# First projection in chunks of 1, 1, 2 and 4 blocks, and a new order of the middle of a decoder layer

### What is the reference?

```python
proj = h @ w_in                                   # 1024 x 3080
q_a, k_a, v_a, x_m, v_m, o_m, gates = jnp.split(proj, SPLIT_POINTS, axis=-1)
attn = _dilated_attention(q_a, k_a, v_a)          # softmax over the keys that the three patterns see
mlstm = _mlstm_mixer(x_m, v_m, o_m, gates, conv_w, conv_b, w_mq, w_mk, b_igate, b_fgate, mh_norm_g)
h = _layer_norm(ALPHA * h + concat([attn, mlstm]) @ w_out, ln1_g, ln1_b)
# expert mixer: 16 best of 128 x 128 product keys per head and token
u = w_down[ib]; a = gelu(einsum('tkd,td->tk', u, xb)) * gate
out = einsum('tk,tkd->td', a, w_up[ib])
h = _layer_norm(ALPHA * h + out, ln2_g, ln2_b)
```

### What does the change do?

The first projection's x and weights are loaded in four chunks of 1, 1, 2 and 4 blocks in place of three of 2, 2 and 4, and split in five steps each. TensorE takes the first half of values 0 before scores 2 and 3, then the gate rows, then its second half, then the turns; the turns 2 and 3 come ahead of values 1 and 2. The four score tiles each have a buffer. ScalarE makes the high parts of KA 2 and 3 after the gates' copies, and spreads those of XT; VectorE runs all four convolutions before the low parts of KA 2 and 3, interleaves masks and counts, and makes the low parts of XT later. The loads of ln1 also wait for the decay arguments.

```diff
-CHUNKS = ((0, 2), (2, 4), (4, 8))
-X_STEPS = ((0, 2), (2, 4), (4, 6), (6, 8))
-W_STEPS = ((0, 1), (1, 2), (2, 4), (4, 6), (6, 8))
+CHUNKS = ((0, 1), (1, 2), (2, 4), (4, 8))
+STEPS = ((0, 1, 0), (1, 2, 1), (2, 4, 2), (4, 6, 3), (6, 8, 3))
...
-        sw = [sb(mix_scope, f"sw{i}", [P, S]) for i in range(2)]
+        sw = [sb(mix_scope, f"sw{i}", [P, KEYS]) for i in range(PAIRS)]
...
             sp.wait_ge(p_ready, PAIRS)
+            sp.wait_ge(decay_args, 1)
...
             scores(0)
             scores(1)
-            values(0)
-            turn_weights(0)
-            turn_weights(1)
+            values(0, range(HALF_K))
             scores(2)
             scores(3)
             pe.wait_ge(mq_copied, 1)
...
             ins.then_inc(turned_rows, 1)
-            values(1)
+            values(0, range(HALF_K, KD))
+            turn_weights(0)
+            turn_weights(1)
...
             ins.then_inc(st_done, 1)
-            values(2)
             turn_weights(2)
             turn_weights(3)
+            values(1)
+            values(2)
...
-            z_bank_free = [(va_copied, 2), (va_copied, KC), (pT_copied, 3), (pT_copied, PAIRS)]
+            z_bank_free = [(va_copied, 2), (va_copied, KC), (pT_copied, PAIRS), (pT_copied, PAIRS)]
...
-            high_x(*X_STEPS[0])
-            high_xm(*W_STEPS[0])
-            for x_step, w_step in zip(X_STEPS[1:], W_STEPS[2:]):
-                if x_step == X_STEPS[1]:
-                    high_xm(*W_STEPS[1])
-                high_x(*x_step)
-                high_xm(*w_step)
...
+            for k0, k1, chunk in STEPS:
+                piece, j = k0 // HALF_K, slice(k0 % HALF_K, k0 % HALF_K + k1 - k0)
+                act.wait_ge(x_in[chunk], 16)
                 run(x_hi[:, k0:k1, :], x_raw[:, k0:k1, :], ACT.Copy).then_inc(x_hi_ready, 1)
...
+                act.wait_ge(xm_w_in[chunk], 16)
                 run(hi[piece][:, j, :], raw[piece][:, j, :], ACT.Copy).then_inc(xm_w_hi_ready, 1)
...
-            high_part(KA, 2)
-            high_part(KA, 3)
             act.wait_ge(gates_done, 1)
...
             silu_tanh(0)
             silu_tanh(1)
+            high_part(KA, 2)
+            high_part(KA, 3)
...
             silu_tanh(2)
             silu_tanh(3)
+            high_part(XT, 0)
...
-            for i in range(SUBS):
-                high_part(XT, i)
+            high_part(XT, 1)
             high_part(VA, 0)
             high_part(VA, 1)
+            high_part(XT, 2)
             for j in range(PAIRS):
                 copy_keys(j)
...
             exp_weights(0)
+            exp_weights(1)
+            high_part(XT, 3)
             high_part(VA, 2)
-            exp_weights(1)
             high_part(VA, 3)
-            copy_turned(0)
-            copy_values(0)
-            copy_turned(1)
+            exp_weights(2)
             act.wait_ge(mk_done, 1)
...
-            exp_weights(2)
             exp_weights(3)
+            copy_values(0)
+            copy_turned(0)
+            copy_turned(1)
...
-            convolve(0)
-            convolve(1)
+            for h in range(MH):
+                convolve(h)
             low_part(KA, 2)
             low_part(KA, 3)
-            convolve(2)
-            convolve(3)
...
             mask_scores(0)
             mask_scores(1)
+            count_weights(0)
+            mask_scores(2)
+            count_weights(1)
+            mask_scores(3)
             low_part(VA, 2)
-            count_weights(0)
             low_part(VA, 3)
-            count_weights(1)
-            low_part(XT, 0)
-            low_part(XT, 1)
-            mask_scores(2)
-            mask_scores(3)
+            count_weights(2)
+            count_weights(3)
...
-            count_weights(2)
-            count_weights(3)
-            low_part(XT, 2)
-            low_part(XT, 3)
-
+            low_part(XT, 0)
+            low_part(XT, 1)
             dve.wait_ge(decay_ready, 1)
             dve.wait_ge(st_done, 1)
...
+            low_part(XT, 2)
+            low_part(XT, 3)
```

More of the change, by code:

```diff
@@ L420, in need_weights, with tall @@
                     pe.wait_ge(w_lo_ready[seg], k // 2 + 1)
-            def tall(o, seg, tokens, signal):
-                for k in range(KD):
+            def tall(o, seg, tokens, ks, signal):
+                for k in ks:
                     need_weights(seg, k)
@@ L427, in tall @@
                                 True, k == 0, k == KD - 1)
-                ins.then_inc(signal, 1)
+                if k == KD - 1:
+                    ins.then_inc(signal, 1)
             pe.wait_ge(zeroed, 1)
@@ L435, in _ @@
             for k in range(KD):
-                x_nth, w_nth = k // 2 + 1, k + 1 if k < 2 else k // 2 + 2
+                nth = k + 1 if k < 2 else k // 2 + 2
                 for wi, xi in ((0, 0), (0, 1), (1, 0)):
-                    if k % 2 == 0 and not wi:
-                        pe.wait_ge(x_lo_ready if xi else x_hi_ready, x_nth)
+                    if (k < 2 or k % 2 == 0) and not wi:
+                        pe.wait_ge(x_lo_ready if xi else x_hi_ready, nth)
                     if (k < 2 or k % 2 == 0) and not xi:
-                        pe.wait_ge(xm_w_lo_ready if wi else xm_w_hi_ready, w_nth)
+                        pe.wait_ge(xm_w_lo_ready if wi else xm_w_hi_ready, nth)
                     for h in range(MH):
@@ L515, in turn_weights, with values @@
                 for c in range(KC):
-                    ins = nc.tensor.transpose(o[:, c * P:(c + 1) * P], sw[p % 2][:, c * P:(c + 1) * P], ident)
+                    ins = nc.tensor.transpose(o[:, c * P:(c + 1) * P], sw[p][:, c * P:(c + 1) * P], ident)
                 ins.then_inc(pT_done, 1)
-            def values(c):
+            def values(c, ks=range(KD)):
                 if c < 2:
@@ L523, in values @@
                     pe.wait_ge(va_copied, 1)
-                tall(pb[c % 2][:], VA, slice((c + 1) * P, (c + 2) * P), va_done)
+                tall(pb[c % 2][:], VA, slice((c + 1) * P, (c + 2) * P), ks, va_done)
             def both_sides(bank, cols, stationary, moving):
@@ L758, in dep @@
                 act.wait_ge(act_step, steps[0])
-            def high_x(k0, k1):
-                act.wait_ge(x_in[min(k0 // 2, 2)], 16)
+            for k0, k1, chunk in STEPS:
+                piece, j = k0 // HALF_K, slice(k0 % HALF_K, k0 % HALF_K + k1 - k0)
+                act.wait_ge(x_in[chunk], 16)
                 run(x_hi[:, k0:k1, :], x_raw[:, k0:k1, :], ACT.Copy).then_inc(x_hi_ready, 1)
-            def high_xm(k0, k1):
-                piece, j = k0 // HALF_K, slice(k0 % HALF_K, k0 % HALF_K + k1 - k0)
-                act.wait_ge(xm_w_in[min(k0 // 2, 2)], 16)
+                act.wait_ge(xm_w_in[chunk], 16)
                 run(hi[piece][:, j, :], raw[piece][:, j, :], ACT.Copy).then_inc(xm_w_hi_ready, 1)
-            high_x(*X_STEPS[0])
-            high_xm(*W_STEPS[0])
-            for x_step, w_step in zip(X_STEPS[1:], W_STEPS[2:]):
-                if x_step == X_STEPS[1]:
-                    high_xm(*W_STEPS[1])
-                high_x(*x_step)
-                high_xm(*w_step)
             def high_part(seg, i):
@@ L839, in exp_weights @@
                 act.wait_ge(s_read, p + 1)
-                run(sw[p % 2][:, 0:KEYS], sw[p % 2][:, 0:KEYS], ACT.Exp, scale=-1.0, bias=negmax[:, p:p + 1]).then_inc(e_done, 1)
+                run(sw[p][:], sw[p][:], ACT.Exp, scale=-1.0, bias=negmax[:, p:p + 1]).then_inc(e_done, 1)
             def copy_turned(p):
@@ L880, in _ @@
             ins.then_inc(decay_ready, 1)
-            copy_values(1)
+            copy_turned(2)
+            copy_turned(3)
             run(lsd[:, 0:1], one, ACT.Sqrt)
@@ L884, in _ @@
             high_weights(1)
-            copy_turned(2)
-            copy_turned(3)
+            copy_values(1)
             copy_values(2)
@@ L973, in low_x @@
             def low_x(n):
-                k0, k1 = X_STEPS[n]
+                k0, k1, _ = STEPS[n]
                 dve.wait_ge(x_hi_ready, n + 1)
@@ L979, in low_xm @@
             def low_xm(n):
-                k0, k1 = W_STEPS[n]
+                k0, k1, _ = STEPS[n]
                 piece, j = k0 // HALF_K, slice(k0 % HALF_K, k0 % HALF_K + k1 - k0)
@@ L984, in low_xm @@
                                 ALU.subtract).then_inc(xm_w_lo_ready, 1)
[L986 to L989, removed]
+            for n in range(len(STEPS)):
                 low_x(n)
-                low_xm(n + 1)
+                low_xm(n)
             dve.wait_ge(wg_hi_ready, 1)
@@ L1037, in mask_scores @@
                     dve.wait_ge(mask_in, 16)
-                if p >= 2:
-                    dve.wait_ge(pT_done, p - 1)
-                v.tensor_tensor_reduce(out=sw[p % 2][:, 0:KEYS], in0=qb[1 + p % 2][:, 0:KEYS], in1=attn_bias,
+                v.tensor_tensor_reduce(out=sw[p][:], in0=qb[1 + p % 2][:, 0:KEYS], in1=attn_bias,
                                        scale=-float(AE) ** -0.5, scalar=-LOWEST, op0=ALU.add, op1=ALU.min,
@@ L1046, in count_weights @@
```

(5 more changed lines are left out.)

### Where does the old version spend its time?

The page is one execution under the profiler, slowest core; times in us unless marked ns, Lnnn a source line. Parts: engine busy times, 40 slices in busy tenths (PEclk is TensorE's granted clock), DMA queues, the critical chain, the costliest instruction groups (busy, mean ns, idle before and its releaser), DMA issues.

```text
span 343.9 us, 4224 instructions; the slowest of 8 cores (340.8 to 343.9 us)
## 1 busy us (share of the span) xinstructions
PE 244.7 (71%) x1577; PEld 134.3 (39%) x1577; DVE 207.0 (60%) x542; ACT 87.8 (26%) x187; POOL 70.1 (20%) x72
## 2 busy tenths in 40 slices
PE   7999999599999994544675564857446556666563
PEld 5787698378997473411131310315001111111010
DVE  1544595878302349499696679453687755545454
ACT  3435579634221030531004100041000040000011
POOL 1000000000000007151433322432514254333000
PEclk9999999989999997695669956787955656555556
DMA  7999865953999987999999999999999999999960
GB/s 199 314 311 332 290 227 169 278 212 80 273 318 343 316 248 218 311 326 330 344 337 346 340 346 335 345 323 316 344 342 337 348 342 338 350 337 342 303 235 31
DMA packets 14772, 101.25 MB, mean 294 GB/s; under 512 B 1820, under 2 KB 2332, under 8 KB 4128
## 3 DMA queue, kind: packets, MB, share of 16 engines
q0 software_dynamic: 9360, 67.11, 57.9%
q1 hardware_dynamic: 5392, 33.88, 31.4%
HBM read 100.72 MB, written 0.26 MB: 294 GB/s over the span
## 4 chain that ended last, share of the span: by engine, by line
DMA 42%; PE 34%; DVE 10%; issue 8%; ACT 4%; POOL 0%; SPq 0%; DVEq 0%; ACTq 0%; POOLq 0%
DMA tile<-in_experts,eidx 38%; PE proj L411 8%; PE proj L735 7%; PE proj L443 6%; PE small L679 3%; DMA raw_even<-in_w_in 3%; PE small L629 2%; DMA raw_even<-in_w_xm 2%; DVE lo_even L999 2%; DVE xd L1264 2%; DVE cy L1006 1%; PE proj L679 1%; PE small L700 1%; PE small L603 1%; ACT hi_even L783 1%
## 5 line engine op out<-in xcount | busy, mean ns | idle before, releaser
L735 PE MATMUL proj<-tile,adiag 128*64 128x512 f32 x256 | 102.6, 916 | 76.8 <-DVE adiag L1272 76.7
L1311 POOL DMA_INDIRECT tile<-in_experts,eidx x63 | 67.2, 1066 | 243.0 <-DVE eidx L1195 128.1
L1264 DVE CUSTOM_DVE_ANT_0 xd<-tile,h 128x1024 f32<-128x1024 f32 x64 | 78.5, 1226 | 47.4 <-DMA tile<-in_experts,eidx 43.3
L735 PEld LDWEIGHTS proj<-tile,adiag 128*64 128x64 f32 x256 | 18.6, 183 | 155.6 <-DVE adiag L1272 149.7
L942 ACT ACTIVATE gel<-dots 128x1 f32<-128x1 f32 x64 | 12.6, 202 | 134.5 <-DVE dots L1264 134.5
L1272 DVE TENSOR_SCALAR adiag<-cst,gel,gate 128x64 f32<-128x64 f32 x64 | 22.7, 357 | 14.6 <-ACT gel L942 14.3
L999 DVE TENSOR_TENSOR lo_even<-raw_even,hi_even 128x1024 fp32r<-128x1024 f32 x8 | 9.5, 1222 | 16.4 <-ACT hi_even L783 16.4
L411 PE MATMUL proj<-hi_even,x_hi 128*128 128x512 f32 x24 | 10.7, 444 | 2.8 <-DVE lo_even L999 2.8
L783 ACT ACTIVATE hi_even<-raw_even 128x1024 fp32r<-128x1024 f32 x8 | 8.1, 1044 | 12.1 <-DMA raw_even<-in_w_in 12.1
L411 PE MATMUL proj<-x_hi,hi_even 128*128 128x384 f32 x32 | 10.9, 340 | 0.0
L411 PE MATMUL proj<-x_lo,hi_even 128*128 128x384 f32 x32 | 10.7, 335 | 0.0
(11 more groups left out here) (230 smaller groups left out, 388.9 us busy)
## 6 DMA issues: line engine op xcount, KB each, us to landing
raw_even<-in_w_in SPq DMA_DIRECT2D x4, 1024.0 KB, 7.7
raw_odd<-in_w_in SPq DMA_DIRECT2D x2, 1024.0 KB, 17.4
w_om<-in_w_in SPq DMA_DIRECT2D x2, 1024.0 KB, 13.0
raw_odd<-in_x_rows SPq DMA_DIRECT2D x2, 1024.0 KB, 9.2
wo_a<-in_w_out SPq DMA_DIRECT2D x1, 2048.0 KB, 13.8
w_vm<-in_w_in SPq DMA_DIRECT2D x1, 2048.0 KB, 10.5
wo_m<-in_w_out SPq DMA_DIRECT2D x1, 2048.0 KB, 11.7
wq_first<-in_w_query SPq DMA_DIRECT2D x1, 2048.0 KB, 17.4
```

The lines of the kernel that those rows point to most:

```text
L735: ins = mm(acc_bank[i * T:(i + 1) * T, :], adiag[n % DIAGS][:], tile[n % SLOTS][:, 1, i * W:(i + 1) * W], start=False, stop=n == TILES - 1)
L1264: v.tensor_tensor_reduce(out=xd[:], in0=tile[n % SLOTS][:, 0, :], in1=h1[:], scale=1.0, scalar=0.0, op0=ALU.mult, op1=ALU.add, accum_out=d ...
L1311: nc.gpsimd.indirect_dma_start(tile[n % SLOTS][:].rearrange("p a d -> p (a d)"), None, experts, bass.IndirectOffsetOnAxis(eidx[:, n // TOP ...
```

### What were the times without the change?

| | |
|---|---|
| time, median of 3 (lowest to highest) | 358.45 us (346.44 to 360.01) |
| the profiled execution's own time | 345.71 us |
| its span on the slowest core, core 7 | 343.9 us (cores 340.8 to 343.9) |
| busy: TensorE, VectorE, ScalarE | 244.7, 207.0, 87.8 us |
| chain of waits: DMA, TensorE, VectorE, issue, ScalarE | 42%, 34%, 10%, 8%, 4% |
| DMA | 101.25 MB, 294 GB/s over the span |
| granted TensorE clock, mean, core 7 | 0.793 |

### Faster or slower?

Change in run time: +2.2%.

| | before | changed |
|---|---|---|
| times, us | 346.44, 346.93, 358.45, 360.01 | 353.04, 354.78, 354.87, 355.00 |
| median | 352.69 | 354.82 |
| ratio, 95% interval | | 1.022 (1.017 to 1.028) |
| span of the profiled execution | 343.9 | 353.2 |

By it the change is slower by 2.2%. The view of the cores, for the changed kernel, already tells that the cores did not fare alike: they differ by 19 us, with the granted clock.

A forecast was written before the change was run, and what follows sets the result against it. Before the gathers, TensorE fed through ScalarE and VectorE splits was the bound; from about 150 us, DMA. Start 1.0 plus middle 4.5, less 0.7 for small waits, gave 4.8 us gained: 341.8 us, range 337.5 to 355.0.

The forecast's parts named there:

- the clock of the short executions before: Whole kernel: the 4.8 us gain was counted from the profiled 345.71 us and lowest timed 346.44 us, giving 341.8 us.
- new small waits: Unplaced deduction: 0.7 us taken off the summed gain of 5.5 us, leaving 4.8 us.
- a one-block start: First projection: a one-block first chunk lets TensorE begin some 2 us sooner, of which 1.0 us was taken as gain.
- The bound of 1.2 us: First projection: last weight chunk split by 18.85 us, TensorE there at 20.08, so at most 1.2 us survive.
- the new middle: Value, key and score work before the mixed products: reordering fills TensorE's waits, counted at 4.5 us.
- the wait for the keys' copies: Middle: TensorE waits 1.58 us while ScalarE makes other high parts first; 1.2 us counted as won.
- the wait for the third value piece: Middle: TensorE stands 2.78 us for its low part; counted as 2.8 us less 1 us left.
- matmuls at a higher clock: Middle: after a shorter pause matmuls run at the full clock or nearer to it, counted at 1.5 us.
- the strongest danger: Middle: VectorE's masks and counts delay mixed products, TensorE's clock falls, 3 us lost, 349.5 us; no separate chance given.
- nothing is lost on the way to the gathers: Expert gathers: DMA is 99% busy from about 150 us, so earlier gains should move the gathers forward whole.

The follow-up runs named there:

- the new middle alone: The changed kernel with the old chunks of 2, 2 and 4 blocks and their split steps put back: 345.72 us against 350.14, ratio 0.987; another chip 344.87, 0.988.
- the new start alone: The kernel before with only the chunks of 1, 1, 2 and 4 blocks and their split steps: 350.14 us against 350.14, ratio 1.001.

### Why was the prediction wrong?

**What decided the measured outcome: a lower granted clock in the changed kernel's executions.** The change was measured at 354.82 us, 1.022 times the short executions of the kernel before (346.44 and 346.93 us). In the profiled execution cores 6 and 7 ran their matmuls at a granted clock of 0.81 from 11 us and cores 0 to 3 from 41 us, up to about 145 us, where the kernel before was profiled at 1.00. The metric is the slowest core, and cores 6 and 7 ended last, at 351.5 and 353.2 us; cores 4 and 5 of the same execution, at 1.00, issued their first gather at 122.3 and 125.6 us in place of 136.8 and 138.8 and ended at 333.9 and 339.1. These two also issued it sooner than in the profile before (128.1 and 128.9) and ended sooner (341.2 and 343.0 there), so already here the new order is not the slower one where the clock is the same. The same kernel, profiled in a later session with all cores at 1.00, issued its first gather on core 7 at 124.5 us and ended at 341.2: 14.3 and 12.0 us sooner.

**The order of the work itself is faster.** In two later sessions, on two chips, with most executions of both kernels short, the changed kernel took 346.16 us against 350.14 and 344.67 against 348.62: ratio 0.989 each time (0.985 to 0.992 and 0.986 to 0.991), a gain of 4.0 us. Both kernels had long executions there, of 357.6 us (changed) and 361.0 to 362.6 (before), again some 4 us apart, and in each the mean clock of cores 6 and 7 was 0.69 to 0.74 in place of 0.77 to 0.82. With the kernel before, that was 6 of 28 executions, with the changed one 2 of 12. In the first comparison it was by their mean clocks all four of the changed kernel, and probably two of the four before (358.45 and 360.01, for which no clock is on record); beside these two the changed kernel's 354.82 is 4.4 us shorter.

**Step: the changed kernel will run at the clock of the short executions before, so count 4.8 us down from their 346.44 us.** This is the step that failed. The forecast took the clock of 1.00 of one profile as given for the changed kernel and allowed for the long executions only through the upper end of its range, 355.0, while it gave a change to slower a chance of 0.06. That the measured 354.82 lies within the range is owed to that allowance and not to the sum. The median of the three times then known, 358.45, stood in plain sight 12 us above the shortest execution, which is the size of the clock's effect. The sum itself is off by a little: 346.44 less 4.8 is 341.6, not 341.8, and the 0.7 us taken off for new small waits has no measured wait behind it. Among the short executions of the later sessions the changed kernel took 346.1 and 344.6 us (medians), 4.3 and 2.8 us above the forecast; 3.2 and 1.8 of these are the kernel before being longer there too (349.9 and 348.5 against 346.7), and the rest is that the change gains 3.7 and 3.9 us by these medians and not 4.8.

**Step: a one-block start gives 1.0 us.** It gave nothing. With the chunks of 1, 1, 2 and 4 blocks alone the kernel took 350.14 us against 350.14, ratio 1.001 (0.999 to 1.004). On core 7 TensorE begins 2.2 us sooner and then waits 0.95 us at block 4, whose load is ready for ScalarE at 18.17 us in place of 17.79. Of the lead 0.6 us is left at the key projection (41.2 us in place of 41.8), and it is gone at the keys' copies, where the wait grows from 1.6 to 2.9 us: ScalarE makes these copies 0.7 us later (61.3 in place of 60.6), as its high parts of the last key weights wait for their load until 40.7 us in place of 40.0. The bound of 1.2 us was read from core 7, the one that began last, at 9.08 us; core 6 began at 7.60 and came to block 4 at 18.60 without waiting. With the new middle in both, on one chip and over eight cores, the new start brings TensorE to block 4 0.2 us sooner (19.4 in place of 19.7) and to the first gather 0.3 us later (125.0 in place of 124.7).

**Step: the new middle gives 4.5 us, from 1.2 of the wait for the keys' copies, 1.8 of the wait for the third value piece and 1.5 of matmuls at a higher clock.** The sum held, and in part by luck, as its parts came out otherwise. The new middle with the old start gave ratios of 0.987 and 0.988, or 4.5 and 4.3 us. On core 7, from which the forecast was read, the mixed products begin at 87.0 us in place of 91.5, and of TensorE's two waits, 4.4 us together, 2.2 were left: 1.2 for the keys, so only 0.4 was won of the 1.2 counted, and 1.0 for the value piece. (The forecast said both that about 2 us and that 1 us would be left of the latter; the sum used 1, and that is what came.) The masks and counts that VectorE now does first, which the forecast named as the strongest danger, did no more than that. Over the eight cores, on one chip with the new start in both, the new middle brings the first mixed product from 92.1 to 87.5 us, and TensorE's idle time between 50 and 92 us falls from 5.4 to 1.7, 2.6 of it at the keys' copies (3.3 us before, 0.8 after). So most of the gain is idle time, more than the 3.0 us counted for it.

The clock gives the smaller part, and not on every core. On core 7 of the kernel before TensorE stood 2.78 us, and then it started the next eight matmuls 0.43 us apart in place of 0.23, at a granted clock of 0.57 over 68 to 72 us, between half and full; that cost some 1.6 us, near the 1.5 counted. After a pause of 0.97 us core 7 of the changed kernel stayed at 1.00. But in that same execution five of the eight cores still fell between 60 and 80 us (to a mean of 0.91, the same as seven of the eight before), though they stood no longer than 0.9 to 1.3 us at a time, and core 2 of the kernel before stood 2.8 us and stayed at 1.00. In the six profiled executions that were otherwise at 1.00, 14 of 16 cores fell with the old middle and 19 of 32 with the new one.

**Step: nothing is lost on the way to the gathers, as DMA is busy 99% after 150 us.** Nearly so: between the kernels with the old and the new middle, both with the new start and on one chip, the first gather comes 4.6 us sooner over the eight cores (129.6 and 125.0 us), and the time of the slowest core fell by 4.0.

**What the lower clock costs.** Between two starts of the 128x512 matmuls of the first projection there were 0.227 us at a clock of 1.00 (four in 0.91 us) and 0.262 at 0.81 (four in 1.05): 1.16 times, less than the clocks' ratio of 1 / 0.81 = 1.23. No run shows why it is less. Core 7 of the changed kernel, at 0.81 against 1.00, comes 3.7 us later to the key projection (44.95 and 41.26 us), 9.7 to the mixed products (96.7 and 87.0) and 14.3 to the first gather. At the end it is 12.0 us. The 2.3 us between are no gift of the clock: in the session at 0.81 the gathers took 181 us from first to last for the kernel before too, and in the session at 1.00 they took 184.

**What stays open.** Why all four changed executions of the first comparison met the lower clock, against a sixth of them elsewhere. They also differ in kind: cores 0 to 3 were low in all four (mean clocks 0.717 to 0.754), and in none of the ten long executions of the later sessions, of whichever kernel. The chip of the first comparison is not on record, so the chip is a possible cause; that the new order meets the lower clock more often on such a chip isn't excluded either. No session since has shown it (the changed kernel had one long execution in six each time, the kernel before 2 in 17 and 4 in 11), and no run tried to bring the lower level about. What is shown is that this order can run without it, that the kernel before has long executions with lower clocks too, and that they are 11 to 14 us longer.

### What carries over to other kernels?

Before a small change is judged on all cores, set the granted clock of every core beside its time, stretch by stretch; a level of 0.81 through the matmul-bound part moved this kernel by 12 us, three times what the reordering gains. Filling a wait for a late load with independent small products was worth the wait here, and on some cores the slow matmuls after it. An earlier first matmul was worth nothing here, as a later load paced the same loop, and that has to be read on the cores that start early as well.

### What did the runs show of the hardware?

The granted clock has a level between half and full, 0.81, that can take hold in mid-run (at 11 us on two cores, at 41 us on four at once), holds for over 100 us, and can spare two cores of a die. That level was read in the windows of one execution of the changed kernel. On the two later chips long executions with lower mean clocks of cores 6 and 7 (0.69 to 0.74) came with the kernel before (6 of 28), the changed one (2 of 12) and the new middle alone (2 of 11), not with the new start alone (0 of 10). At 0.81 these 512-column matmuls slow down by 1.16, not 1.23. After pauses of 0.9 to 2.8 us TensorE's granted clock fell for some microseconds on some cores and not on others, in the same execution.
